# Two weight loads of a hybrid attention and pooling layer move from the sync engine's queue to ScalarE's

**Profile.** The page is one execution under the profiler, slowest core; times in us unless marked ns, Lnnn a source line. Parts: engine busy times, 40 slices in busy tenths (PEclk is TensorE's granted clock), DMA queues, the critical chain, the costliest instruction groups (busy, mean ns, idle before and its releaser), DMA issues.

```text
span 270.6 us, 7543 instructions; the slowest of 8 cores (264.3 to 270.6 us)
## 1 busy us (share of the span) xinstructions
PE 246.1 (91%) x2013; PEld 146.3 (54%) x2042; DVE 181.6 (67%) x455; ACT 180.1 (67%) x462; POOL 146.7 (54%) x201
## 2 busy tenths in 40 slices
PE   0679849999999999999999999999999999999991
PEld 0356537565557555555676776674545555455650
DVE  5561236476777676877675756677684568888866
ACT  3555555889865487588497676767586478667552
POOL 2354322357888569757068764505167455614583
PEclk9999997999999999999999999999999999999999
DMA  5999999953789837975993659869936367359735
GB/s 149 281 285 324 246 179 236 368 197 119 273 311 254 199 108 194 178 165 142 231 150 64 132 160 211 248 151 189 225 91 161 65 183 168 60 182 238 243 125 188
DMA packets 55021, 51.90 MB, mean 192 GB/s; under 512 B 40453, under 2 KB 43014, under 8 KB 54982
## 3 DMA queue, kind: packets, MB, share of 16 engines
q1 hardware_dynamic: 54272, 51.26, 74.1%
q10 hardware_dynamic: 710, 0.17, 0.3%
HBM read 33.53 MB, written 8.45 MB: 155 GB/s over the span
## 4 chain that ended last, share of the span: by engine, by line
PE 82%; DMA 7%; SPq 6%; issue 2%; DVE 1%; ACT 0%; POOL 0%; DVEq 0%; ACTq 0%; POOLq 0%
PE ring L581 38%; PE ring L668 20%; PE sS L610 8%; DMA sb_slots<-x_ext 7%; PE ob L633 4%; SPq L425 4%; PE ring L557 3%; SPq L434 2%; PE ring L620 2%; PE ring L548 2%; PE ring L537 2%; PE ring L641 1%; PE ring L651 1%; PE sS L613 0%; DVE sb_slots L845 0%
## 5 line engine op out<-in xcount | busy, mean ns | idle before, releaser
L581 PE MATMUL ring<-sb_hT,sb_Win_b 128*128 128x512 bf16 (+4 forms) x596 | 109.2, 333 | 0.8 <-issue 0.2
L755 ACT ACTIVATE sb_P<-sb_sc,sb_nm 128x385 bf16<-128x385 f32 x128 | 78.0, 610 | 37.9 <-DVE sb_nm L828 29.9
L828 DVE CUSTOM_DVE_ANT_0 sb_sc<-sS,sb_B 128x385 f32<-128x385 f32 x128 | 66.3, 554 | 30.3 <-PE sS L610 16.1
L581 PEld LDWEIGHTS ring<-sb_hT,sb_Win_b 128*128 128x128 bf16 x608 | 53.8, 98 | 45.3 <-issue 1.2
L668 PE MATMUL ring<-sb_Wout_b,sb_G 128*128 128x512 bf16 x242 | 57.9, 379 | 0.9 <-issue 0.3
L668 PEld LDWEIGHTS ring<-sb_Wout_b,sb_G 128*128 128x128 bf16 x256 | 24.1, 98 | 25.2 <-issue 0.5
L1031 POOL TENSOR_TENSOR sb_slots<-sb_os,sb_slots 128x1024 f32<-128x1024 f32 x14 | 33.3, 2395 | 0.0
L610 PE MATMUL sS<-sb_kz,sb_qT 128*128 128x384 bf16 x128 | 32.2, 330 | 0.0
L927 POOL TENSOR_SCALAR sb_r<-sb_ms 128x1 f32<-128x1 f32 x15 | 4.5, 300 | 48.7 <-ACT sb_junk L761 48.5
L761 ACT ACTIVATE sb_junk<-ring 128x512 bf16<-128x512 f32 x32 | 18.8, 588 | 11.8 <-PE ring L668 10.6
L690 ACT ACTIVATE sb_junk<-sb_slots 128x1024 bf16<-128x1024 f32 x18 | 18.9, 1053 | 11.5 <-DMA sb_slots<-x_ext 11.3
(11 more groups left out here) (96 smaller groups left out, 331.5 us busy)
## 6 DMA issues: line engine op xcount, KB each, us to landing
sb_slots<-x_ext SPq DMA_DIRECT2D x34, 512.0 KB, 5.2
y<-sb_slots SPq DMA_DIRECT2D x14, 512.0 KB, 3.6
sb_slots<-w_in SPq DMA_DIRECT2D x8, 512.0 KB, 10.7
sb_slots<-w_out SPq DMA_DIRECT2D x8, 512.0 KB, 5.4
sb_Wout_b<-w_in SPq DMA_DIRECT2D x4, 512.0 KB, 14.9
sb_G<-w_in SPq DMA_DIRECT2D x4, 512.0 KB, 15.8
sb_B<-tab_scr SPq DMA_DIRECT2D x8, 144.0 KB, 13.7
sb_os<-w_in SPq DMA_DIRECT2D x2, 512.0 KB, 13.2
```

The source lines that it names most:

```text
L581: m = pe.matmul(bank(tok)[:, off:off + m_], lhsT=Win_b[:, dk, wcol:wcol + 128], rhs=hT[:, dk, col:col + m_], start=(dk == 0), stop=(dk == 7))
L755: act.activation(out=P[:, (n - 1) % 3, 31 + 385 * g:416 + 385 * g], in_=sc[:, g, :], func=AF.Exp, bias=nm[:, g:g + 1], scale=-1.0, accum_o ...
L828: dve.tensor_tensor_reduce(out=sc[:, g, :], in0=sS[:, g, 0:385], in1=B[:, 4 * (c // 2) + 2 * g + c % 2, 1 - g:386 - g][:, ::-1], scale=-1. ...
```

**Old kernel.**

- time, median of 3 runs: 270.96 us (269.76 to 272.01)
- the profiled execution: 271.76 us, span of its slowest core 270.6 us
- spans of the 8 cores: 264.3 to 270.6 us
- busy: TensorE (matmul), VectorE, ScalarE, GpSimd: 91%, 67%, 67%, 54%
- granted TensorE clock of the 8 cores: 0.991 to 0.999
- HBM read, written: 33.53 MB, 8.45 MB
- sync engine's DMA queue: 51.26 MB, 74.1% of the 16 engines' span
- ScalarE's DMA queue: 0.17 MB, 0.3%
- chain that ended last, by engine: TensorE 82%, DMA 7%, sync engine's issues 6%

**Task.**

```python
h = rmsnorm(x, pre_norm_g)
q, k, v, g_a, u_p, g_p = split(h @ w_in)       # 512, 128, 128, 512, 512, 512 columns
a = banded_attention(q, k, v, rel_bias, sink) * silu(g_a)   # |i-j| <= 128, 8 q heads, 2 kv heads, hd 64
p = multiscale_pool(u_p, pool_w, pool_scale) * silu(g_p)    # centred means over 2, 4, 8, 16 tokens
mixed = concatenate([a, p]) @ w_out
x = x + rmsnorm(mixed, post_norm_g)
```

**Change tried.** Pieces 0 and 1 of W_in, 512 KB each, leave the sync engine's list. ScalarE issues them with the same shape to the same buffers, ahead of its loads of the sink and the mask ends and of its first computation. The load helper takes the engine as an argument.

```diff
 FRONT_TEXT = """
-slot.0 slot.1 slot.2 slot.3 slot.4 early.0 early.1 early.2 early.3 early.4 early.5 slot.5 slot.6 slot.7 slot.8 bias.0 bias.1 slot.9 bias.2 bias.3
+slot.0 slot.1 slot.2 slot.3 slot.4 early.2 early.3 early.4 early.5 slot.5 slot.6 slot.7 slot.8 bias.0 bias.1 slot.9 bias.2 bias.3
     early.6 bias.4 bias.5 bias.6 early.7 bias.7 early.8 poolw.0 early.9
 """
...
+    def load_w_in(engine, job, dst, name):
+        blk, dk0, nk = WJOBS[job]
+        c0, nc_ = WBLK[blk]
+        engine.dma_start(out=dst.rearrange("p (k c) -> p k c", k=nk),
+                         in_=w_in_d[dk0 * 128:(dk0 + nk) * 128, c0:c0 + nc_].rearrange("(k p) c -> p k c", p=128)).then_inc(sig[name], 16)
+
     def sp_program():
         sp = nc.sync
...
             elif kind == "early":
-                load_w_in(i, early[i], f"lw{i}")
+                load_w_in(sp, i, early[i], f"lw{i}")
...
         act.dma_start(out=ohs, in_=onehot_d[:, :]).then_inc(sig["ld_e"], 16)
+        for i in range(2):
+            load_w_in(act, i, early[i], f"lw{i}")
         act.dma_start(out=sinkb[:], in_=sink_d[:, :]).then_inc(sig["ld_sink"], 16)
```

More of the change, by code:

```diff
@@ L435, in load @@
             elif kind == "cast":
-                load_w_in(tok[1], dst, f"ld{i % NSLOT}")
+                load_w_in(sp, tok[1], dst, f"ld{i % NSLOT}")
             elif kind == "wout":
```

**Effect.** Slower: a run takes 1.3% more time than it did.

The changed kernel is slower: 274.0 us median (272.41 to 274.36) against 270.73 us for the kernel before beside it, a ratio of 1.0126 with a 95% interval of 1.0086 to 1.0166. The profiled execution took 274.24 us. The ratios in this document are estimated from undisturbed executions alone and need not equal the quotient of two medians; beside the experiments the kernel before took 270.55 us in the median. The slowest core is now core 4 (span 273.1 us); before it was core 6 (270.6 us). Which core is slowest changes from one execution to the next: in four executions of the changed kernel it was core 4, 3, 7 and 3.

A forecast was written before the change was run, and what follows sets the result against it. The prediction took loads to bound the kernel up to the first scores. About 1 us won at the start less 0.3 us of disturbance took 270.96 to about 270.3 us, within 267.5 and 273.2 us 8 times in 10.

The forecast's parts named there:

- The k and v weights run beside the first x tiles instead of behind the fifth: First loads: 1 MB of weights shares with x tiles; tiles one to four land perhaps 1 to 3 us later.
- The tile that lands at 37.01 us: The x tile whose load ends the chain of waits before the first scores; claimed to land unchanged.
- its landing should stay: That x tile has the same 1 MB ahead of it or beside it, so it still lands at 37.01 us.
- k, v and q are done by about 30.6 us, and TensorE then waits for x tiles anyway: Before the first scores: early delays of tiles, squares and first k matmuls have slack on TensorE.
- About 1 us won at the start: From 0 to 5 us, engines 42% busy: a second queue issuing from about 2.5 us fills perhaps 1 us.
- ScalarE issues two more loads, 0.6 to 0.8 us each.: Before ScalarE's first square at 5.97 us: two added issues of 0.6 to 0.8 us each, a loss with slack.
- The end moves by what the first scores move: After the first scores at 43.17 us TensorE is over 95% busy, so their shift passes to the end.
- The strongest way to the other side: Before the first scores: later tiles delay k and q's weight casts, 3 us survive, 274 us; slower by over 1% given 0.15.
- Its other branch: At the first scores: bias loads waiting for the table's store come too late, also 274 us; slower by over 1% given 0.15.

**Why the prediction was wrong.**

The prediction was 270.3 us with a range up to 273.2 us; the time was 274.0 us. The main cause of the outcome is that the second 512 KB piece of the k and v weights landed later on ScalarE's queue than on the sync engine's. On core 4 its cast began at 22.47 us instead of 17.91 us (18.0 to 21.8 us in the mean of eight cores), TensorE waited 4.24 us in the middle of k, and its clock fell. It landed late because two busy queues advanced packet for packet, and its packets were 1 KB beside 4 KB and 2 KB ones. With that piece made late on the sync engine's queue alone, and nothing moved to ScalarE, the kernel took 274.35 us, a ratio of 1.0111 to the kernel before; with the two loads on ScalarE's queue reading 4 KB rows it took 271.02 us, a ratio of 1.0022.

- **"The k and v weights run beside the first x tiles instead of behind the fifth", with the tiles as those that pay.** This step failed, and it is the main one. The prediction took it that the tiles pay for the sharing, with tiles one to four 1 to 3 us later, and put a later landing of the weights at nothing. The queues shared packet for packet: 268 against 270 packets in 4 us, but 0.94 against 0.28 MB, since a tile's packets are 4 KB and a weight piece's 1 KB (core 4, from 10 to 14 us). The tiles lost little: on core 4 the square of the fourth, which waited for its load, began at 12.81 us instead of 12.05 us, and the first half of k at 18.59 us instead of 17.42 us. The weights lost, though they were issued earlier: the second piece was issued at 3.3 us instead of 3.9 us and landed at 22.3 us instead of 17.7 us.
- **"The tile that lands at 37.01 us": "its landing should stay".** Half right. On core 4 the ninth x tile landed at about 32.5 us with the change, and its square, which waited for it, began at 32.71 us before. On core 6 it was issued at 15.2 us instead of 17.0 us and landed at about 33.4 us instead of 37.01 us. How much of that is the change and how much the difference between two executions is open.
- **Slack: "k, v and q are done by about 30.6 us, and TensorE then waits for x tiles anyway".** This step failed too. It was read from core 6, the slowest, whose ninth tile landed at 37.01 us. On core 4 the loads were ahead: in the kernel before, its timeline has ScalarE's eviction of q waiting for TensorE, and two squares of x tiles behind it with no wait for a load. The next one, at 32.71 us, waited 0.88 us for its tile:

```profile
28.47 1.09 ACT L728 ACTIVATE sb_qT<-ring 128x512 bf16<-128x512 f32 x2 [0.32 <-PE ring L569]
29.44 1.06 ACT L690 ACTIVATE sb_junk<-sb_slots 128x1024 bf16<-128x1024 f32 x1
30.68 1.06 ACT L690 ACTIVATE sb_junk<-sb_slots 128x1024 bf16<-128x1024 f32 x1
32.71 1.06 ACT L690 ACTIVATE sb_junk<-sb_slots 128x1024 bf16<-128x1024 f32 x1 [0.88 <-DMA sb_slots<-x_ext]
```

  There the slack was 0.88 us. Added up over the seventh to ninth tiles, ScalarE's waits for x tiles in the kernel before were 0.5 to 1.9 us on seven cores and 3.9 us on core 6, while v came 3.7 us later in the mean. v came 5.3 us later on core 4 (20.81 to 26.15 us) and the first scores 6.3 us later (37.66 to 43.98 us). On core 6, where the slack was real, v came 3.0 us later and the first scores 2.0 us earlier, with the earlier tile. A core other than the slowest took over the end.
- **TensorE's clock.** No term of the sum stood for it. The granted clock of core 4 fell to 0.71 and 0.60 between 20 and 30 us, around and after a wait of TensorE of 4.24 us, and v took 3.30 us instead of 1.95 us. With 48 small matmuls in that wait the clock stayed at 1.00 and the kernel took 272.43 us, a ratio of 1.0046 to the kernel before; the mean of the first scores came 1.0 us earlier than with the change. The Trainium skill, "TensorE: Matmul & The Clock Gate", section "Part 1: The HAM clock gate (the "warmup" mystery)", says that the clock is set by how busy the array has been recently; by that section the filler keeps it, and the trace agrees, with 1.00 on all eight cores from 20 to 30 us.
- **"About 1 us won at the start" by a second queue.** Not seen. In the first 5 us the DMA share was 0.48 in the mean of the cores where it was 0.45 before, and they moved 132 GB/s where it was 134.
- **"ScalarE issues two more loads, 0.6 to 0.8 us each."** Right in size, 0.74 us each on core 4, and right that it has slack. But the two small loads behind them took 1.10 and 1.48 us to issue, so its first square began at 8.36 us instead of 5.16 us (core 4). On core 4 the fourth square waited 0.81 us for its load, so nothing of the late start was left by then. With the small loads put ahead of the weights ScalarE's own work began earlier (5.38 us instead of 6.77 us), and the kernel was no faster: 276.2 us.
- **"The end moves by what the first scores move."** Held in the mean of the cores, 3.0 us for the first scores and 2.6 us for the spans.
- **The strongest way to the other side**, k and the casts delayed by 3 us and 274 us as the time, named the right place, and its 274 us is the measured time. It blamed late x tiles, where the weights themselves were late, so that the number agrees is in part luck. Its other branch, bias loads that come too late, did not happen: VectorE waited for none of them. The 0.15 for slower by over 1% was too little.

**What to carry to other kernels.**

Two busy DMA queues shared packet for packet here, so a load in small packets lost when it moved to a second queue beside loads in large ones, even though it was issued earlier: it took 23% of the bytes against 4 KB rows with packets of 1 KB. Work out when the moved load will land from its packets and those it will meet, and ask who waits for it. Read the slack from every core: the slowest one may be the only one that has it.

**What the runs showed of the hardware that was not expected.**

- The second queue's share of the bytes followed the ratio of the packet sizes, roughly: 0.28 against 0.94 MB with 1 KB beside 4 KB packets, 0.44 against 0.86 MB beside 2 KB packets, 0.61 against 0.59 MB with 4 KB on both.
- ScalarE's issue of the two small loads behind the weights took 1.10 and 1.48 us on core 4. In the kernel before the same two took 0.45 and 0.48 us on that core, and 0.80 and 0.54 us on core 6.
- In the changed kernel a wait of 2.72 us on core 6 left its clock at 1.00, and one of 4.24 us on core 4 brought it down: v took 1.95 us on the one and 3.30 us on the other. The length of the wait alone does not decide it: with the second piece late on the sync engine's queue, core 1 waited 2.41 us and v took 1.95 us, and core 2 waited 2.35 us and v took 3.36 us.
